# A mixture-of-experts step on one core: spill groups placed inside fixed groups, whole 1 MiB matrices on a ring of three places

## The edit

A *phase* is now one whole matrix kind of one group: PART_A is w1, PART_B is w3, PART_C is w2, always four matrices of 1 MiB, loaded with 8 KiB in a row for each partition. The 36 phases of a layer stand in one list, and phase k lies in place k mod 3 of the same twelve slots; its load waits until phase k-3 is done. Spill groups 8 to 11 become *guests* of the fixed groups 1, 3, 5 and 6 (HOSTS): A(n), [C of an earlier guest], A(guest), B(n), B(guest), C(n). So the list is 0A 0B 0C 1A 8A 1B 8B 1C 2A 8C 2B 2C 3A 9A 3B 9B 3C 4A 9C 4B 4C 5A 10A 5B 10B 5C 6A 10C 11A 6B 11B 6C 7A 11C 7B 7C. Guests have their own buffer of gathered tokens and their own bank. `gather` signals each half, `down` signals each half of its columns, and the high and low parts follow by halves. On VectorE the low part of the result now comes after the next pick, and in group 0 after `spilled()` (the spill groups' tables). SyncE's and GpSimd's loops over the layers are unrolled; the loads of the next layer's vectors and operands are issued only in layer 0, and SyncE starts the next layer's first w_in units as soon as the last phase of their place is done.

```diff
-ORDER = (0, 1, 8, 2, 9, 3, 10, 4, 11, 5, 6, 7)
+HOSTS = (1, 3, 5, 6)
+PHASES = []
+for n_ in range(STATIC):
+    PHASES += [(n_, PART_A)]
+    if guest(n_ - 1) is not None:
+        PHASES += [(guest(n_ - 1), PART_C)]
+    if guest(n_) is not None:
+        PHASES += [(guest(n_), PART_A)]
+    PHASES += [(n_, PART_B)]
+    if guest(n_) is not None:
+        PHASES += [(guest(n_), PART_B)]
+    PHASES += [(n_, PART_C)]
+PLACES = 3
...
-            with sp.Fori(0, L) as l:
+            for l in range(L):
                 def free(g):
                     if g >= RING:
                         sp.wait_ge(*unit_done.at(l, g - RING + 1))
+                    elif l > 0:
+                        sp.wait_ge(*phase_done.at(l - 1, last_of_place(g // QUAD) + 1))
...
+                def fixed_load(k, b):
+                    g, part = PHASES[k]
+                    src = a[("moe_w1", "moe_w3", "moe_w2")[part]][l, QUAD * g + b]
+                    sp.dma_start(quarter(k, b), src.rearrange("(p j) n -> p (j n)", p=P)).then_inc(fixed_landed[k % PLACES].sem, 16)
...
+                for k in range(PLACES, len(PHASES)):
+                    if PHASES[k][0] < STATIC:
+                        sp.wait_ge(*phase_done.at(l, k - PLACES + 1))
+                        held(sp)
+                        for b in range(QUAD):
+                            fixed_load(k, b)
...
-                for part in range(3):
-                    sp.wait_ge(*used[part].at(l, NG_ALL))
...
+                for k, (g, part) in enumerate(PHASES):
                     if g < STATIC:
                         continue
+                    pool.wait_ge(*phase_done.at(l, k - PLACES + 1))
+                    held(pool)
+                    for b in range(QUAD):
+                        col = QUAD * (g - STATIC) + b
+                        pool.indirect_dma_start(out=quarter(k, b), out_offset=None,
+                                                in_=a[("moe_w1", "moe_w3", "moe_w2")[part]].rearrange("l e (p j) n -> (l e p) (j n)", p=P),
...
+                def up(g, part):
+                    k, spill = PHASES.index((g, part)), g >= STATIC
...
+                    c0 = FF * part
                     for j in range(KT):
                         for b in range(QUAD):
+                            ins = pe.matmul(U[spill][CAP * b:CAP * b + CAP, c0:c0 + FF], xg[spill][:, j, CAP * b:CAP * b + CAP],
+                                            quarter(k, b)[:, j * FF:j * FF + FF], start=(j == 0), stop=(j == KT - 1))
+                    ins.then_inc(phase_done.sem, 1)
...
                 gather(0)
+                turn_back(0)
+                for n in range(STATIC):
+                    earlier, now = guest(n - 1), guest(n)
                     up(n, PART_A)
+                    if earlier is not None:
+                        turn_hidden(earlier)
                         scatter(n - 1)
+                        down(earlier)
+                    if now is not None:
+                        gather(now)
+                        turn_back(now)
+                    if now is not None and earlier is not None:
+                        scatter(earlier)
+                    elif n > 0 and earlier is None:
+                        scatter(n - 1)
+                    if now is not None:
+                        up(now, PART_A)
                     up(n, PART_B)
+                    if earlier is not None and now is None:
+                        scatter(earlier)
+                    if n + 1 < STATIC:
+                        gather(n + 1)
+                    turn_hidden(n)
+                    if now is not None:
+                        up(now, PART_B)
+                    if n + 1 < STATIC:
+                        turn_back(n + 1)
                     down(n)
-                scatter(NG_ALL - 1)
+                scatter(STATIC - 1)
...
                 for n in range(STATIC):
...
+                    hidden_turned(n)
+                    if now is not None:
+                        gated_hidden(now)
                     if n == 0:
                         spilled()
+                    if n + 1 < STATIC and guest(n + 1) is not None:
+                        picks(guest(n + 1))
+                    elif n + 2 < STATIC:
                         picks(n + 2)
+                    y_low(n)
```

More of the change, by code:

```diff
@@ L86, with guest, down_before, last_of_place @@
 COLS = NE + EXTRA
-ORDER = (0, 1, 8, 2, 9, 3, 10, 4, 11, 5, 6, 7)
-NG_ALL = len(ORDER)
-assert sorted(ORDER) == list(range(STATIC + SPILL))
+NG_ALL = STATIC + SPILL
 NOWHERE = 4096.0
+HOSTS = (1, 3, 5, 6)
+assert len(HOSTS) == SPILL and max(HOSTS) < STATIC - 1
 PART_A, PART_B, PART_C = range(3)
-PART_DMAS = (2 * QUAD, 2 * QUAD, QUAD)
+def guest(n):
+    return STATIC + HOSTS.index(n) if n in HOSTS else None
+PHASES = []
[10 more added lines that the diff above has]
+PLACES = 3
+GATHERS = [0]
+for n_ in range(STATIC - 1):
+    GATHERS += ([guest(n_)] if guest(n_) is not None else []) + [n_ + 1]
+BS = [g for g, part in PHASES if part == PART_B]
+CS = [g for g, part in PHASES if part == PART_C]
+assert len(PHASES) == 3 * NG_ALL and sorted(GATHERS) == list(range(NG_ALL))
+def down_before(g):
+    at = [n for n in range(STATIC) if (guest(n) == g if g >= STATIC else n + 1 == g)]
+    if not at:
+        return None
+    n = at[0]
+    if g < STATIC and (guest(n) is not None or n == 0):
+        return None
+    return guest(n - 1) if guest(n - 1) is not None else n - 1
+DOWN_BEFORE = [down_before(g_) for g_ in range(NG_ALL)]
+def last_of_place(place):
+    return max(k for k in range(len(PHASES)) if k % PLACES == place)
+def loads(place, until, fixed):
+    return sum(k % PLACES == place and (g < STATIC) == fixed for k, (g, part) in enumerate(PHASES[:until]))
 def win_at(u):
@@ L470, in build, with quarter, landed, nth @@
         block = ctx.enter_context(nc.Block())
-        def quarter(part, b):
-            u = QUAD * part + b
+        def quarter(k, b):
+            u = QUAD * (k % PLACES) + b
             return ring[:, u, :] if u < RING else ring2[:, u - RING, :]
[L477 to L485, removed]
+        def landed(k):
+            fixed = PHASES[k][0] < STATIC
+            place = k % PLACES
+            return (fixed_landed if fixed else spill_landed)[place], loads(place, k + 1, fixed) * QUAD * 16
+        def nth(order, g):
+            return order.index(g) + 1
         def ring_wait(eng, l, slot, k):
@@ L626, in _ @@
                 pool.dma_start(dst, src).then_inc(par_landed.sem, 16)
-            with pool.Fori(0, L) as l:
+            for l in range(L):
                 pool.wait_ge(*kde_ready.at(l, 1))
@@ L1336, in down @@
-                def down(n):
-                    pe.wait_ge(*hid_ready.at(l, n + 1))
+                    elif DOWN_BEFORE[g] is None:
+                        pe.wait_ge(*xg_ready.at(l, 2 * at - 2))
+                    for i in range(2):
+                        if DOWN_BEFORE[g] is not None:
+                            pe.wait_ge(*ylo_ready.at(l, 2 * nth(CS, DOWN_BEFORE[g]) - 1 + i))
+                        for j in range(4 * i, 4 * i + 4):
+                            out = B[5 + i][:, (j % 4) * P:(j % 4) * P + P]
+                            for q, (part, s) in enumerate(((tok_hi, 0), (tok_lo, 0), (tok_hi, 1), (tok_lo, 1))):
+                                ins = pe.matmul(out, part[:, s, j, :], pick[:, s, :], start=(q == 0), stop=(q == 3))
+                        ins.then_inc(xg_psum.sem, 1)
```

261 lines of the change are left out of this document (126 added, 135 removed).

## The computation

```
def hier_moe(h, p):                       # 4 groups of 8 experts: top-1 group, top-2 experts in it
    ...
    hid = silu(einsum('bnd,edf->bnef', h, p['moe_w1'])) * einsum('bnd,edf->bnef', h, p['moe_w3'])
    return einsum('bnef,efd->bnd', hid * gate[..., None], p['moe_w2'])
```

## Where the time went without the edit

| | us |
|---|---|
| median of three runs | 1075.41 |
| lowest and highest | 1072.95, 1083.3 |
| the profiled execution's own time | 1078.03 |
| its span in the trace | 1076.2 |
| mean granted TensorE clock in it | 0.88 |

### Profiler output for the unedited kernel

How to read it: one execution, slowest core, us unless ns; L and a number is a source line. 1 busy time by engine, 2 the same in 40 slices (tenths; PEclk the granted TensorE clock), 3 DMA queues, 4 the chain that set the end, 5 groups by cost and what they waited for, 6 DMA issues and landing times.

```text
span 1076.2 us, 17005 instructions
## 1 busy us (share of the span) xinstructions
PE 856.7 (80%) x6613; PEld 521.6 (48%) x6613; DVE 386.2 (36%) x731; ACT 250.8 (23%) x486; POOL 205.6 (19%) x223
## 2 busy tenths in 40 slices
PE   4699899968687797968449999996889879895755
PEld 3288567753243353433126965685434435342313
DVE  1439984354021121210035788626422112121003
ACT  2447144230000010100026632614101001010002
POOL 4000100030517244200000001003052724430000
PEclk9599899968799998988878998998888899898887
DMA  9945848699996959699962495669978596979981
GB/s 331 338 125 205 308 176 286 205 341 349 351 350 225 381 192 340 230 411 397 368 214 93 157 365 184 232 208 327 345 293 281 206 376 198 349 239 413 398 358 40
DMA packets 117097, 300.89 MB, mean 280 GB/s; under 512 B 32911, under 2 KB 58434, under 8 KB 108562
## 3 DMA queue, kind: packets, MB, share of 16 engines
q1 hardware_dynamic: 89180, 286.61, 72.6%
q0 software_dynamic: 25296, 11.55, 3.9%
q10 hardware_dynamic: 2534, 1.56, 0.5%
HBM read 392.51 MB, written 1.47 MB: 366 GB/s over the span
## 4 chain that ended last, share of the span: by engine, by line
PE 41%; DMA 29%; SPq 10%; DVE 7%; issue 6%; ACT 4%; POOL 2%; ACTq 0%; DVEq 0%; POOLq 0%
DMA ring<-in_moe_w 24%; PE bank L1331 8%; SPq L584 8%; PE bank L1001 7%; PE bank L1236 5%; PE bank L1350 5%; PE bank L944 3%; DMA ring<-in_moe_w,rows 3%; DMA ada<-in_ada_w 2%; PE bank L1312 2%; SPq L581 2%; PE bank L1123 1%; ACT hT L692 1%; DMA ring<-in_w_in 1%; PE bank L1147 1%
## 5 line engine op out<-in xcount | busy, mean ns | idle before, releaser
L1331 PE MATMUL bank<-ring,xg 128*32 128x512 f32 x1536 | 222.2, 732 | 99.9 <-DMA ring<-in_moe_w 98.7
L1331 PEld LDWEIGHTS bank<-ring,xg 128*32 128x32 f32 x1536 | 54.3, 131 | 246.5 <-issue 133.3
L668 POOL DMA_INDIRECT ring<-in_moe_w,rows x128 | 127.9, 999 | 234.2 <-PE bank L1331 199.6
L1350 PE MATMUL bank<-ring,hidT 128*32 128x512 f32 x768 | 100.9, 672 | 32.3 <-DMA ring<-in_moe_w 15.6
L1771 DVE SCALAR_TENSOR_TENSOR hid<-bank,gslot,act 128x256 f32<-128x256 f32 x24 | 16.3, 678 | 279.4 <-ACT act L892 279.4
L1312 PE MATMUL bank<-pick,tok_hi 128*128 128x128 f32 x384 | 94.3, 290 | 3.2 <-DVE pick L1714 3.2
L1312 PE MATMUL bank<-pick,tok_lo 128*128 128x128 f32 x384 | 93.1, 286 | 0.0
L1312 PEld LDWEIGHTS bank<-pick,tok_hi 128*128 128x128 f32 x384 | 78.0, 203 | 23.1 <-issue 19.6
L892 ACT ACTIVATE act<-bank 128x256 f32<-128x256 f32 x24 | 9.2, 384 | 337.0 <-PE bank L1331 337.0
L1787 DVE TENSOR_TENSOR y_lo<-bank,y_hi 128x512 fp32r<-128x512 f32 x48 | 30.9, 687 | 150.6 <-ACT y_hi L897 150.6
L1312 PEld LDWEIGHTS bank<-pick,tok_lo 128*128 128x128 f32 x384 | 78.2, 204 | 0.0
(11 more groups left out here) (325 smaller groups left out, 1255.3 us busy)
## 6 DMA issues: line engine op xcount, KB each, us to landing
ring<-in_moe_w SPq DMA_DIRECT2D x256, 512.0 KB, 14.2
ring<-in_moe_w SPq DMA_DIRECT2D x64, 1024.0 KB
ring<-in_ada_w SPq DMA_DIRECT2D x48, 1024.0 KB, 7.8
ring<-in_w_in SPq DMA_DIRECT2D x14, 1024.0 KB, 9.2
ada<-in_ada_w SPq DMA_DIRECT2D x8, 1024.0 KB, 24.5
ring<-in_w_out SPq DMA_DIRECT2D x8, 1024.0 KB, 8.5
ring<-in_moe_w,rows POOLq DMA_INDIRECT x160, 6.8
wuq<-in_mla_wuq POOLq DMA_DIRECT2D x3, 768.0 KB, 8.9
```

The costliest lines, as they stand in the source:

```text
L668: pool.indirect_dma_start(out=quarter(part, b)[:, w * 1024:(w + 1) * 1024], out_offset=None, in_=a[name].rearrange("l e (p h j) n -> (l e ...
L1331: ins = pe.matmul(U[n % 2][CAP * b:CAP * b + CAP, :].rearrange("p (w n) -> p w n", w=2), xg[:, 4 * part + jj, CAP * b:CAP * b + CAP], w, s ...
L1350: ins = pe.matmul(B[5 + i][CAP * b:CAP * b + CAP, :], hidT[:, m, CAP * b:CAP * b + CAP], w, start=(m == 0), stop=(m == 1))
```

## Measured

Change in run time: -4.9%.

The changed kernel took 1023.3 us in the median of four runs (1018.62 to 1029.19), the kernel before 1075.68 on the same chip: a ratio of 0.9505, 95% interval 0.9433 to 0.9577. Forecast were 1007 us and a range of 972 to 1056. The profiled execution took 1018.62 with a span of 1016.7, against 1078.03 and 1076.2: by the spans 59.5 us less, where the prediction's sum was 68.

The account below looks back on a forecast made before the run. The prediction took the queue of expert-weight loads as the bound. Gains of 33.3 and 31.2 us in the layers, plus 1.8 and 2, summed to 68: profiled 1078.03 becomes 1010, median 1007, range 972 to 1056.

Parts of the forecast that it names:

- a slower stream: Rival, 7%: expert loads run at about 350 GB/s, 12.0 us a phase, 27 us more a layer, giving 1061 us.
- of TensorE: Rival, 7%: in host pairs waits drop TensorE's clock, so it becomes the bound; 53 us more, 1060 us.
- the queue that never stops: Rival, 8%: ring places empty sooner than counted, the 35 us of gaps vanish in both layers, giving 937 us.
- One sign of being right: Expert halves: DMA share over 0.9, with some five short dips a layer.
- Guests came in time: Guest loads: 14 to 15 us from gate to use, 18 to 20 available; the late-guests rival had 8%.
- The sum from 1A to the end: Expert half after group 1's first load: twenty phases 204, gaps 35, last down 3.7, owned blocks 7 us a layer.
- The gaps: Weight queue empty at C of groups 1, 3, 5 and B and C of 6: together 35 us a layer.
- The 6.8: Queue empty for 6.8 us at each host's C (groups 1, 3, 5), which waits for the guest's A.
- the 2 us from request to full flow: Each gated weight load: 2 us estimated from SyncE's issues, counted within the gaps.
- The price of a phase: Each fixed phase of 4 MiB in the expert half: 10.2 us of queue time, range 9.9 to 10.9.
- The start and the small edits: Layer starts: 1A at 261 and 781 us as before; small edits: 1.8 us at layer ends, 2 from earlier w_in.
- 2.9 us for the end of a layer and the boundary: Layer end and next layer's start: 0.9 us from halved copies and 2 from earlier w_in loads.

Follow-up runs that it names:

- a3: Changed kernel with each guest's loads moved one phase later, so a host's C waits for its own A: 1006.5 us, ratio 0.9355.
- a0: The changed kernel run once more, unaltered, as the yardstick for the runs beside it: 1022.2 us, ratio 0.9516.
- a1: Kernel before, old phase order, with the new load form (one DMA per matrix, 8 KiB rows) and 256-column products: 1038.0 us, ratio 0.9648.
- a2: Changed kernel, new order, with each fixed matrix loaded in the old form, two DMAs of 4 KiB rows: 1046.9 us, ratio 0.9726.
- a10: Changed kernel with hosts 1, 3, 5, 7 and guest, fixed, fixed order from the fourth phase, except the last three: 1004.4 us, ratio 0.9328.
- a4: Changed kernel with each fixed matrix loaded by two DMAs of 8 KiB rows, one per half of the partitions: 1379.5 us, ratio 1.2841.

## Looking back

### Why the prediction came out as it did

*The direction, and the bound: right.* The queue of the weights stayed the bound; the rivals of a slower stream (398 GB/s while it works) and of TensorE (220 of 276 us busy) are gone by the windows, the queue that never stops by the stops. The Trainium skill's 358 GB/s ("DMA: Bandwidth & Descriptors", section "Where 436 GB/s comes from") is passed by 416 here again. One sign of being right was missed: the DMA share of the expert halves is 0.88 and 0.85, not over 0.9. Guests came in time, but by less than forecast. For 9B, 10B and 11B the use came 16.3 us after the first issue, where 18 to 20 were said. Four guest loads took 14.1 to 15.3 us from the first issue to the landing of the last while the weights' queue ran (9A and 10A), so they took no longer than the 14 to 15 forecast, and a3 shows how near they were. They took 6.7 us (11A, as many small packets) where that queue was about to stand still. So the weights' packets beside them seem to hold them up, by some 8 us, which no run tried by itself.

*The sum from 1A to the end: right, by two misses that cancel.* Forecast were 249.7 us in layer 0; from 266.87 to 519.4 it took 252.5. In layer 1 the forecast was 242.7; from 755.24, where TensorE begins on 1A, to 997.04 it took 241.8. The gaps were sized too long: 35 forecast, 26.6 and 20.0 measured. The 6.8 was met at C of 3 and C of 5 in layer 0, with 3.3 in layer 1; C of 1 stopped for only 1.9 and 0.7, C of 6 for 3.3 and 4.1 in place of 7.2, and B of 6 for 7.8 and 6.7 where 7.2 was said. A part of this is the 2 us from request to full flow: the first packet came 1.0 to 1.1 us after the end of the gate's products. The price of a phase was sized too short: 10.2 us forecast; 4.19 MB at 397 GB/s are 10.6, and the twenty phases of layer 1 with the small pauses between them took 241.8 - 20.0 - 3.6 = 218, 10.9 each. So the two terms that were mis-sized are the price, which leaned on the 8 KiB row of one 9 us window for a whole layer, and the gaps. In layer 1 the one is 14 us too short and the other 15 too long; that the sum came out is luck.

*The start and the small edits: wrong by 9.5 us, of which 2.6 came back elsewhere.* The first product of layer 0 was 3.5 us later. In the profiles of after, a0 and a3, whose programs are the same up to there, it lies at 243.0, 240.8 and 238.4, so most of this can be scatter. The stop ahead of 1A wasn't in the list of gates at all: I took 1A's landing from the kernel before. There the queue ran on until 287.9, since more of the first group was still on its way; here the last packets of the ring's three phases end at 242.7, before TensorE's first product. It made 1A 2.4 us late in layer 0 beyond the later start; in layer 1 TensorE began on 1A 1.8 us sooner after its first product than before. And 2.9 us for the end of a layer and the boundary turned into a loss of 0.7. Together with the sums above, 3.5 + 2.4 + 2.8 + 3.6 in layer 0 and at its end, less 1.8 and 0.9 in layer 1 and 0.8 at the tail, these are the missing 8.8.

*What the forecast didn't say: which part of the change earns what.* It opened with the spill group that wastes the queue, and the sum then priced both halves in one. The runs part them: of the 62 us in the experts the form takes 40 where it comes first (a1) and 32 where it comes second (a2), the order 30 or 22. The row of 423 against 384 GB/s pointed at this already: 10%, where the working rates of the two kernels differ by 7%.

The median moved by 52 us and the profiled execution by 59.5: the profile of the changed kernel is the shortest of its four runs, that of the kernel before lay 2.6 above its median. That is the rest of the distance from 1007 to 1023.

### What to carry to other kernels

Part the time of a full queue into the time in which it works and the time in which it stands (length times share, from one row of the windows): the form of a load acted mostly on the first, the order of the gates on the second, and a change that touches both is two predictions. In a ring of three places count how many of any three neighbours in the list load from the stream; where it is one, the stream can stop for what the products up to the next gate take beyond that one's transfer. The runs show a second way to stop, a gate that comes late because TensorE itself is late (1A here, C of 1 in a10). Then ask at both ends: what is the gate of the first load behind the prefetch, and what comes after the last.

### What the runs showed that was not expected

Loads to 64 neighbouring partitions passed at 579 ns a packet of 8 KiB where loads to all 128, or to every other one, took 314 to 316: a4 lost 357 us to it, more than anything else here changed. A matrix in one DMA of 4 KiB rows and one in two DMAs of 8 KiB rows cost the same, 16 to 17 us over one DMA of 8 KiB rows. And ten products that raised TensorE's granted clock to 1.00 ahead of the experts changed nothing, because it had fallen back to 0.50 by the time the first expert products came; at the host's first part a granted clock of 0.68 or of 1.00 goes with a stop of the queue of 6.8 us or of 3.3.
